# A window of 1 MB in place of 2 MB for the last 6 MB of a weight stream

### What is the reference?

```python
def swiglu(h, w_in, w_out):
    gate, up = jnp.split(h @ w_in, 2, axis=-1)
    return (jax.nn.silu(gate) * up) @ w_out

for l in range(DEPTH):                       # DEPTH = 2
    x = x + 0.5 * swiglu(rmsnorm(x, norm_g[l, 0]), ffn_w_in[l, 0], ffn_w_out[l, 0])
    h = rmsnorm(x, norm_g[l, 1])
    m, ... = conv_heads_mixer(h, ...) if l % 2 == 0 else pool_mixer(h, ...)
    x = x + m
    x = x + 0.5 * swiglu(rmsnorm(x, norm_g[l, 2]), ffn_w_in[l, 1], ffn_w_out[l, 1])
y = rmsnorm(x, final_norm_g)
```

### What does the change do?

In the last 6 MB a piece that begins at column `lo` now waits until all that ends at or ahead of `lo - 2048` (1 MB) has landed, in place of `lo - 4096` (2 MB). The pieces, their order, the loads ahead of them and all the arithmetic stay the same.

```diff
--- before.py
+++ after.py
@@ -186,7 +186,7 @@
 TAIL_AT = [TAIL_BEGIN + sum(TAIL_PIECES[:n]) for n in range(len(TAIL_PIECES) + 1)]
 STORES_AFTER = len(TAIL_PIECES) - 6
 assert TAIL_AT[-1] == END and {*LOAD_AT[TAIL:]} <= {*TAIL_AT}
-FLIGHT = 2
+FLIGHT, TAIL_WINDOW = 2, UNIT // 2
 GAP = P
 Y_COLS = (slice(0, 3 * HALF // 8), slice(3 * HALF // 8, HALF))
 
@@ -424,7 +424,7 @@
                 lo = TAIL_AT[part]
                 if lo in LOAD_AT:
                     room(load_of(lo))
-                ahead = lo - (FLIGHT - 1) * UNIT
+                ahead = lo - TAIL_WINDOW
                 pieces = sum(end <= ahead for end in TAIL_AT[1:])
                 if pieces:
                     sp.wait_ge(tail_landed[pieces - 1], 16)
```

### What did one profiled run look like?

How to read it: one execution, slowest core, us unless ns; L and a number is a source line. 1 busy time by engine, 2 the same in 40 slices (tenths; PEclk the granted TensorE clock), 3 DMA queues, 4 the chain that set the end, 5 groups by cost and what they waited for, 6 DMA issues and landing times.

```text
span 465.6 us, 5978 instructions; the slowest of 8 cores (462.8 to 465.6 us)
## 1 busy us (share of the span) xinstructions
PE 368.5 (79%) x2346; PEld 185.2 (40%) x2346; DVE 62.1 (13%) x199; ACT 68.5 (15%) x187; POOL 15.1 (3%) x26
## 2 busy tenths in 40 slices
PE   0998989999996789988867787666867698666685
PEld 0932325899992343323222222222222432223344
DVE  0300101110158930000000100000000310000000
ACT  1200001200185351111110010000200121010200
POOL 1000000000024400000000000000000000000000
PEclk9999999999997899998998798999998799989999
DMA  7999999999999999999999999999999999999995
GB/s 220 324 342 342 341 345 338 346 341 348 341 345 340 348 336 335 350 343 336 352 342 343 342 350 343 338 350 343 349 346 345 341 343 345 345 334 343 341 330 188
DMA packets 13251, 156.13 MB, mean 335 GB/s; under 512 B 1516, under 2 KB 2668, under 8 KB 3880
## 3 DMA queue, kind: packets, MB, share of 16 engines
q1 hardware_dynamic: 12528, 154.65, 96.8%
q10 hardware_dynamic: 696, 1.11, 0.7%
HBM read 154.85 MB, written 0.91 MB: 334 GB/s over the span
## 4 chain that ended last, share of the span: by engine, by line
DMA 98%; issue 1%; PE 0%; SPq 0%; ACT 0%; DVE 0%; ACTq 0%; DVEq 0%
DMA w_sb<-stream 98%; PE psum L923 0%; SPq L407 0%; SPq L416 0%; ACT w_sb L652 0%; ACT x_room_sb L647 0%; PE psum L934 0%; ACT rms_sb L594 0%; DVE r_sb L1141 0%; SPq L430 0%; DVEq L1140 0%; ACTq L651 0%; ACTq L593 0%; ACTq L646 0%
## 5 line engine op out<-in xcount | busy, mean ns | idle before, releaser
L763 PE MATMUL psum<-w_sb,norm_room_sb 128*64 128x512 f32 (+2 forms) x640 | 143.6, 595 | 39.3 <-DMA w_sb<-stream 33.8
L763 PEld LDWEIGHTS psum<-w_sb,norm_room_sb 128*64 128x64 f32 x640 | 49.3, 146 | 124.6 <-issue 119.8
L763 PE MATMUL psum<-w_sb,hidden_room_sb 128*64 128x512 f32 x176 | 44.5, 645 | 17.8 <-DMA w_sb<-stream 17.7
L708 PE MATMUL psum<-w_sb,norm_room_sb 128*32 128x512 f32 (+1 forms) x576 | 53.5, 522 | 4.3 <-DMA w_sb<-stream 4.2
L735 PE MATMUL psum<-hidden_room_sb,w_sb 128*128 128x96 f32 x352 | 39.7, 275 | 0.0
L735 PEld LDWEIGHTS psum<-hidden_room_sb,w_sb 128*128 128x128 f32 x352 | 39.5, 192 | 0.4 <-issue 0.4
L708 PEld LDWEIGHTS psum<-w_sb,norm_room_sb 128*32 128x32 f32 x576 | 19.8, 110 | 36.6 <-issue 33.5
L763 PEld LDWEIGHTS psum<-w_sb,hidden_room_sb 128*64 128x64 f32 x176 | 14.1, 146 | 45.5 <-issue 45.5
L923 PE MATMUL psum<-w_sb,hidden_room_sb 128*64 128x128 f32 (+2 forms) x182 | 22.6, 378 | 6.5 <-DMA w_sb<-stream 6.5
L1158 DVE SCALAR_TENSOR_TENSOR w_sb<-psum,r_sb,norm_room_sb 128x512 f32<-128x512 f32 (+1 forms) x9 | 6.4, 707 | 156.0 <-PE psum L763 100.5
L683 PE MATMUL psum<-x_room_sb,w_sb 128*128 128x96 f32 x96 | 13.1, 300 | 11.3 <-DVE x_room_sb L983 11.3
(11 more groups left out here) (111 smaller groups left out, 141.6 us busy)
## 6 DMA issues: line engine op xcount, KB each, us to landing
w_sb<-stream SPq DMA_DIRECT2D x70, 2048.0 KB, 12.2
w_sb<-stream SPq DMA_DIRECT2D x3, 1024.0 KB, 9.1
w_sb<-stream SPq DMA_DIRECT2D x2, 768.0 KB, 8.6
w_sb<-stream SPq DMA_DIRECT2D x2, 512.0 KB, 8.8
w_sb<-stream SPq DMA_DIRECT2D x2, 384.0 KB, 8.7
w_sb<-stream SPq DMA_DIRECT2D x4, 128.0 KB, 7.5
x_gains_sb<-x_gains ACTq DMA_DIRECT2D x1, 404.0 KB, 9.7
w_sb<-stream SPq DMA_DIRECT2D x1, 256.0 KB, 7.4
```

Of the source, the lines that this page charges most:

```text
L708: mm = pe.matmul(psum[s * GROUP:(s + 1) * GROUP, EARLY_BANK[t] + g, 0:2 * width], xn[:, k, g * GROUP:(g + 1) * GROUP], weights(c, at + 2 * ...
L763: mm = pe.matmul(psum[half_rows(h), b, 0:rhs[h].shape[-1]], lhs[h], rhs[h], start=start, stop=stop)
```

### How long did it take before?

| | |
|---|---|
| median of 3 runs | 467.5 us (467.12 to 468.34) |
| the profiled execution, its time | 467.49 us |
| its span, slowest core (core 1) | 465.6 us |
| spans of the 8 cores | 462.8 to 465.6 us |
| DMA share of the chain that ended last | 98% |
| HBM read | 154.85 MB, 334 GB/s over the span |
| TensorE busy | 368.5 us (79%) |
| granted TensorE clock by core | 0.927 to 0.956 |

### What did the forecast say?

The prediction took the DMA engines to bound the tail, with 3.1 us of queued work covering a turnaround of 1.7 to 2.2 us. Counting 0.4 us of gain and no loss, it forecast 467.1 us, range 465.3 to 469.3.

### Did it help?

New time over old: 1.0059, so slower.

| | before | after |
|---|---|---|
| median (6 runs each) | 467.33 us | 470.39 us (469.85 to 471.06) |
| ratio to before | | 1.0059 (95% interval 1.0044 to 1.0074) |
| spans of the 8 cores, profiled execution | 462.8 to 465.6 us | 464.7 to 469.0 us |
| TensorE busy on the slowest core | 368.5 us | 369.6 us |

The kernel became slower by 0.59%, 2.8 us. The work is the same, and the DMA row of the page shows where the time went: it used to stand at 9 up to the last slice and now dips in the last but two (slices of 11.7 us, the third from the end begins at 433.8 us).

The account below looks back on a forecast made before the run.

Parts of the forecast that it names:

- What bounds the kernel: In the tail, DMA transfers chain until the last weights land at 459.47 us; the 6.1 us after that stay unchanged.
- The turnaround: At each wait in the tail, issue, start of traffic and notice of landing together take 1.7 to 2.2 us.
- the notice of landing: At the end of a transfer, the time until its landing is noticed, estimated at 0.5 to 1 us.
- The lead of the other engines: At the end of the stream, most of the 16 DMA engines ended about 1.5 us ahead of the last.
- slack: At a tail wait, 3.1 us of queued work less the turnaround leaves the slowest engine 0.9 to 1.4 us.
- that costs nothing while the same engines stay last: In tail rounds, engines ahead of the slowest may idle some tenths of a microsecond, at no cost.
- 0.4 us of gain: In the tail, lagging engines may get more bandwidth and regain part of 1.5 us; 0.4 us gained, none lost.
- The size of one round: In the rival case, each of five tail rounds loses some 0.4 us.
- The rival that the prediction named: In the tail, the last engine changes or turnaround exceeds 3.1 us: 469.5 us; slower by over 0.3% got 0.23.

### Why was the prediction wrong?

The main cause of the slower time: with 1 MB queued in place of 2 MB, a wait for a landing on all 16 DMA engines costs time, because the queue behind the awaited transfer is too short. With nothing changed but one piece that waited for the unit ahead of the last 6 MB, and 0.5, 1 or 1.5 MB queued behind that unit, the kernel took 3.4, 1.7 and 0.3 us more than before; with only the last nine pieces under the 1 MB window it took 1.9 us more; with the whole change 2.8 us (ratio 1.0059, 1.0044 to 1.0074). At the first of these waits the average engine runs out of work: on the slowest core the busy share of the DMA engines fell to 0.08 for a microsecond (the hole, below), and idle time is 1.3 us of the loss. The other 1.4 us are packets that stayed open for longer on busy engines, and why they did stays open.

- **What bounds the kernel: right.** The prediction held that the DMA chain sets the end and that what follows the last landing is untouched. TensorE did not matter (368.5 and 369.6 us busy), and the time from the landing of the unit ahead of the last 6 MB to that of the last piece grew from 18.8 to 21.5 us, which is the loss. The prediction took 459.47 us for the landing of the last weights. Three more pieces landed behind that, the last at 460.49 us, and 5.1 us, not 6.1, follow it; nothing in its sum hung on this.
- **The turnaround: near in sum, wrong in its parts.** From an issue to the landing it was put at 1.7 to 2.2 us: 0.4 us to issue, 0.8 us from the issue to its traffic (read from a state store), and 0.5 to 1 us for the notice of landing. A piece of 1 MB, issued with about 1 us of work left on the mean engine, landed on that engine after 5.3 us, 2.2 us beyond its 3.1 us of transfer. But the 0.8 us counted from the start of the store's issue and so held the 0.4 us already, the notice took 0.34 us (the median, from the closing write of 4 bytes to the landing), and with 0.5 MB queued the first packet of the piece came 0.94 to 2.3 us after the issue. That the sum came near is luck: its start was put too short for half of the cores and its notice too long. The store was issued when the stream had all but ended, and was the light case. The Trainium skill, "DMA: Bandwidth & Descriptors", section "Latency and other measured facts", puts access to HBM at 0.2 us on average and 2 us at high load. No run here takes the access to HBM out of these 0.94 to 2.3 us, so the two are not compared further.
- **The lead of the other engines: right in size, read once and then set aside.** The prediction put it at 1.5 us from how the DMA share fell off at the end; the trace's landings give 1.4 us for the mean engine and 2.4 us from the first to the last. With 3.1 - 2.2 = 0.9 us of slack, the mean engine had to fall dry, and the prediction said so ("some tenths of a microsecond in a round").
- **The step that failed: "that costs nothing while the same engines stay last".** The prediction reckoned by the slowest engine, which never runs dry, put the idle time of the others at no cost, and even hoped for 0.4 us of gain. The end of the stream went with the average engine instead: idle time of a mean engine rose by 1.3 us and its packets' time by 1.4 us, and the time to the last landing by 2.6 us. Right behind the hole the step nearly holds: the last engine's landing of the piece issued there came only 0.5 us later than before, counted from the landing of the unit ahead. But the loss reached it by and by, 1.5 us at the ninth piece and 2.6 us at the last. The hole does draw the engines together: the landings of the piece issued at it are spread over 1.5 us, not 2.3, and stay at 1.3 to 1.7 us up to the ninth piece. In the last four the spread is back at 1.9 to 2.2 us (2.5 before), and the last engine came 1.4 us behind the mean at the end, against 1.5 us before. So what the others lost was not given back. The records do not name the engine of a landing, so whether the same engine stays last is not shown. With 0.5 MB queued the engines did stay together to the end (the last 0.8 us behind the mean), as the prediction hoped, and the kernel was 3.4 us slower all the same. The Trainium skill, "DMA: Bandwidth & Descriptors", section "Why a DMA increments its semaphore by 16 and not by 1", says that the engines of one DMA finish independently and that the semaphore counts them. The trace agrees: 16 landings of one load over 2.4 us, and a wait for all 16 ends with the last of them.
- **The size of one round: too small.** The rival that the prediction named, a loss of 0.4 us in each of five rounds (469.5 us, already above the end of its range at 469.3 us), had the right sign. The loss is in fewer and larger lumps: the first wait alone costs 1.7 us, and the nine later ones together 1.9 us.
- **What was not foreseen: busy engines that move less.** Behind the hole core 3 shows a DMA share of 0.99 at 278 GB/s, where before it had 1.01 at 326. The median packet of 6144 bytes took 234 ns in both kernels, the mean 294 and then 331 ns. One thought is that the slow packets are those with which an engine starts from an empty queue. The trace speaks against it for most of them: in the 5 us with the hole the packets lost 0.63 us per engine and MB over their median times (0.57 before), and in the next 10 us, with hardly any idle time, 0.92 (0.60 before). The cause stays open, and with it half of the loss.

### What carries over to other kernels?

A window of transfers in flight must cover the turnaround and the lag of the last engine together, here 2.2 + 1.7 = 3.9 us, or 1.3 MB at 337 GB/s, as an estimate from these traces. It fits with what was measured at a single wait: 1.5 MB cost nothing that could be told, 1 MB cost 1.7 us. Reckon with the average engine and not with the last one, and read the lag from the spread of a transfer's 16 landings. A DMA share near 1 is no proof that nothing is lost; read the GB/s beside it. And the last DMA of a chain of waits need not be the last to land: 16 matmuls behind it, where 4 belong to each of the last pieces, are the sign.

### What did the runs show of the hardware that was not expected?

- The time from an issue to the first packet differs between cores by more than a microsecond. With 0.5 MB queued, it was 0.94 to 0.96 us on four cores and 1.8 to 2.3 us on the other four, in one execution, and the piece landed on the mean engine 5.8 to 5.9 us and 7.8 to 8.2 us after its issue. Why a core falls on one side isn't known.
- A core that has starved does not make up for it. Core 3 moved 418 GB/s in the first full microsecond after the hole, but over the eight cores the fourth microsecond behind the awaited landing has 355 GB/s, and the best microsecond of each core in the steady stream of the kernel before has 426 to 458 GB/s.
- The spread between the first and the last of 16 engines is 2.4 us for loads of 2 MB and for pieces alike, and it doesn't add up along the stream. A hole closes it to 1.5 us. With the whole change it stayed closed for eight pieces and opened again in the last four; with 0.5 MB queued it was 1.3 us to the end.
- On core 3 of the kernel after, TensorE, which had nothing to do in 440:441, was granted 0.72 and then 0.50 of its clock, the lower of its two levels (1.2 GHz of 2.4 GHz), until 445. It stood at a busy share of 1.00 for three microseconds there; the chain of that core runs through transfers alone in this stretch, so the end did not depend on it.
